# Laying the last layer's attention into its recurrence: a two-layer hybrid encoder on eight cores

## The chip, the cores and the metric

The kernel runs as one program on the 8 cores of one Trainium2 chip (two dies of four cores). The metric is the device time of the slowest core in microseconds, as the median of several runs; beside it stands a profile of one execution, read on its slowest core, core 5. PE is TensorE, DVE VectorE, ACT ScalarE, POOL GpSimd, SP the engine that issues the loads.

## What is computed

Two sequences of 512 tokens, width 1024, go through two equal layers and a final norm:

```python
h = rms_norm(x) @ w_in               # q, kv latents, rotary key, GDN q k v, z, a, b
mla = softmax(q k^T) v                # 8 heads of 64 + 32 rotary, q/k/v from latents
q, k, v = silu(conv3(qkv)); q, k = l2_normalize(q), l2_normalize(k)
for both directions, chunks of 64:    # gated delta rule, 8 heads of 64
    m = tril(k k^T * beta * decay);  u, w = (1 + m)^-1 (v*beta, k*beta*exp(g))
    v_new = u - w S;  o = q S + (q k^T * decay) v_new;  S = S * exp(g) + k^T v_new
y = concat(mla, rms_norm(o_fwd + o_bwd) * silu(z))
x = x + y @ w_out;  x = x + (silu(n(x) @ w_gate) * (n(x) @ w_up)) @ w_down
```

## The kernel before

Four cores hold one sequence, and each core has a block of 128 tokens of its own in it. In layer 0 every core computes all 512 tokens of its sequence. In layer 1 (LAST) keys, values and their latent are still computed for 512 tokens, but queries, z and what follows for the own block only. All products are in fp32 split into a high and a low half, three products each (high by high, low by high, high by low: L1845 to L1847, and L1816 to L1818 for the streamed weights of layer 1). ACT or POOL, DVE make the halves (split_1 L630, low_1 L1241).

Each engine's program is written out by hand as a sequence of waits and instructions; nothing reorders it. Where two jobs stand in one engine's queue, the second waits for the first, whatever it needs itself.

Layer 1 goes through these stages. (1) The projection: 20 tiles in the order ORDER, ten of 512 tokens (wide) and ten of the own block (narrow, 128 or 130 columns); convolution on DVE (L1484 to L1489), and side jobs put behind tiles by PE_BEHIND, ACT_BEHIND and DVE_BEHIND. (2) Beside it DVE inverts the 32x32 triangular blocks of all chunks and heads: by_problem transposes the Gram blocks (L1363), eliminate does 31 steps (L1377, L1382), ACT copies the result (inverse_copied), and inverse_back transposes it back (L1398). INV_AT says behind which tile which steps stand. (3) Q, K and V are projected up; the Q loop on DVE applies the rotary embedding (L1525 to L1529), with the last seven eliminations in between. (4) The own attention, attend_own, head by head: scores (PE L2159), maximum (DVE L1618), exp (ACT L836), softmax (DVE L1629, L1631), turn by transposes (PE L2174), copy (ACT L845), values (PE L2187), halves of the output (ACT L823, DVE L1539). Between them stand inverse_back and level5, the products that join the 32x32 blocks into 64x64 (PE L2209, L2221), and the keys transposed for the recurrence (PE L1932, ACT L691). (5) The recurrence, eight steps of 64 tokens for both directions d. A step has three groups of sixteen 64x64 products per direction (helper heads, L1932): ks from the state, v_new through the inverse, and the state update; DVE does ks, rest and st (L1662, L1666, L1674), ACT vn (L945), POOL kg and ssc. The last two steps also read out (helper two, L2250). keep_clock (L1803) puts products whose results nobody reads between the groups and into the attention. (6) The first OUT_EARLY blocks of w_out, the head norm, the other blocks, then the feed-forward part with its weights streamed through RAW_SLOTS buffers.

Layer 0 interleaves attention (512 queries) and recurrence already and has the same inverse.

The own block is picked by select_own (L1263, L1265): four operations multiply each block of the sequence by a 0 or 1 and add.

## Time and profile before

| | us |
|---|---|
| median of 3 runs (lowest, highest) | 1315.33 (1312.78, 1318.33) |
| the profiled execution: its time, its span | 1317.39, 1315.6 |
| spans of the eight cores | 1297.4 to 1315.6 |
| busy on core 5: PE, DVE, ACT, POOL | 1165.2, 574.8, 523.6, 437.7 |
| share of PE in the chain that ended last | 72% |

A row of a window gives the engines' busy time in it; a row of a group the instructions of one line; times in a timeline are from the span's start. Layer 1 runs from about 850 to the end.

### The profile page before, as it was taken

The numbers are of one execution on the slowest core, as the hardware profiler recorded it, in microseconds if no ns is written. First come the engines' busy times: TensorE is split into PE (matmuls) and PEld (weight loads), VectorE is DVE, ScalarE is ACT, GpSimd is POOL, SyncE is SP. The second block draws the span as 40 slices with busy tenths as digits, with TensorE's granted clock in tenths as the row PEclk, the third lists the DMA queues.
The fourth block names the chain that finished last, engine by engine and source line by source line (L and its number), as shares of the span: only waits on it lengthen the run. The fifth ranks groups of instructions, "written<-read, shape, count | busy, mean of one in ns | idle before, by whom it ended". The sixth has DMA issues, their size and how long they took to land.

```text
span 1315.6 us, 20547 instructions; the slowest of 8 cores (1297.4 to 1315.6 us)
## 1 busy us (share of the span) xinstructions
PE 1165.2 (89%) x8750; PEld 897.3 (68%) x8750; DVE 574.8 (44%) x871; ACT 523.6 (40%) x782; POOL 437.7 (33%) x281
## 2 busy tenths in 40 slices
PE   3999788799989799999999999778879767988998
PEld 1777575346657588888888877567768346867876
DVE  1446999745541200000000000365789641437876
ACT  3674337464332322222222122357333513126775
POOL 2543336103123545555454444446324101310000
PEclk9899899999999899989989999889876878998888
DMA  4122121000303132322323323212221001117984
GB/s 150 49 65 65 49 67 46 1 2 2 98 1 96 48 96 81 96 88 89 96 84 88 93 83 87 63 49 67 80 64 49 0 1 66 50 68 252 328 288 168
DMA packets 31851, 109.05 MB, mean 83 GB/s; under 512 B 3728, under 2 KB 3856, under 8 KB 31760
## 3 DMA queue, kind: packets, MB, share of 16 engines
q1 hardware_dynamic: 31760, 107.74, 26.2%
q8 instruction: 69, 1.13, 0.4%
q14 instruction: 22, 0.18, 0.0%
HBM read 107.20 MB, written 0.52 MB: 82 GB/s over the span
## 4 chain that ended last, share of the span: by engine, by line
PE 72%; DVE 16%; ACT 5%; issue 4%; POOL 3%; DMA 1%; SPq 0%; DVEq 0%; ACTq 0%; POOLq 0%
PE banks L1845 14%; PE banks L1846 14%; PE banks L1847 14%; PE banks L1932 5%; PE banks L1816 3%; PE banks L1817 3%; PE banks L1818 3%; PE banks L1803 2%; PE banks L2087 2%; PE banks L2071 2%; DVE TT L1398 2%; DVE INV_A L1363 2%; PE banks L2250 2%; PE banks L1809 1%; DVE banks L1382 1%
## 5 line engine op out<-in xcount | busy, mean ns | idle before, releaser
L1095 POOL TENSOR_TENSOR Wlo<-Wraw,Whi 128x1024 fp32r<-128x1024 f32 (+2 forms) x120 | 277.5, 2314 | 416.1 <-ACT Whi L637 416.1
L1845 PE MATMUL banks<-H_hi,Whi 128*128 128x512 f32 x656 | 278.1, 424 | 41.9 <-POOL H_lo L1081 15.2
L637 ACT ACTIVATE Whi<-Wraw 128x1024 fp32r<-128x1024 f32 (+2 forms) x120 | 123.4, 1029 | 406.4 <-PE banks L1847 406.3
L1846 PE MATMUL banks<-H_lo,Whi 128*128 128x512 f32 x656 | 270.4, 412 | 0.0
L1847 PE MATMUL banks<-H_hi,Wlo 128*128 128x512 f32 x656 | 270.0, 412 | 0.0
L1845 PEld LDWEIGHTS banks<-H_hi,Whi 128*128 128x128 f32 x656 | 133.0, 203 | 81.0 <-issue 37.1
L1846 PEld LDWEIGHTS banks<-H_lo,Whi 128*128 128x128 f32 x656 | 133.1, 203 | 29.0 <-issue 2.4
L1847 PEld LDWEIGHTS banks<-H_hi,Wlo 128*128 128x128 f32 x656 | 132.8, 202 | 28.7
L1727 DVE TENSOR_TENSOR tmp<-SG,banks 128x512 f32<-128x512 f32 x22 | 15.1, 687 | 238.5 <-PE banks L1847 238.5
L1710 DVE TENSOR_TENSOR X<-X,banks 128x512 f32<-128x512 f32 x16 | 11.0, 688 | 164.3 <-PE banks L1847 164.3
L1845 PE MATMUL banks<-A_hi,Whi 128*128 128x512 f32 x176 | 72.3, 411 | 0.0
L1846 PE MATMUL banks<-A_lo,Whi 128*128 128x512 f32 x176 | 71.4, 406 | 0.0
L1847 PE MATMUL banks<-A_hi,Wlo 128*128 128x512 f32 x176 | 71.4, 406 | 0.0
L1241 DVE TENSOR_TENSOR Wlo<-RAW,Whi 128x1024 fp32r<-128x1024 f32 x38 | 46.6, 1230 | 12.9 <-ACT Whi L630 12.6
L1241 DVE TENSOR_TENSOR W2lo<-RAW,W2hi 128x1024 fp32r<-128x1024 f32 x36 | 44.0, 1226 | 12.8 <-ACT W2hi L630 12.8
L1803 PE MATMUL banks<-C 128*128 128x128 f32 (+1 forms) x192 | 47.8, 364 | 0.9 <-DVE rest L1666 0.9
L630 ACT ACTIVATE Whi<-RAW 128x1024 fp32r<-128x1024 f32 x38 | 40.2, 1059 | 16.7 <-PE banks L1818 16.6
L583 ACT ACT_TABLE_LOAD x35 | 44.9, 1283 | 1.3 <-PEq L2467 0.7
L630 ACT ACTIVATE W2hi<-RAW 128x1024 fp32r<-128x1024 f32 x36 | 38.0, 1059 | 15.3 <-PE banks L1818 15.1
L1551 DVE TENSOR_REDUCE stat<-banks 128x1 f32<-128x512 f32 x32 | 22.1, 690 | 45.8 <-PE banks L2071 45.8
L1153 POOL MEMSET st<- 128x256 f32 x4 | 1.1, 312 | 119.1 <-PE banks L2187 84.1
L1845 PEld LDWEIGHTS banks<-A_hi,Whi 128*128 128x128 f32 x176 | 34.7, 197 | 8.2 <-issue 0.5
(265 smaller groups left out, 2106.3 us busy)
## 6 DMA issues: line engine op xcount, KB each, us to landing
Wraw<-w_gu SPq DMA_DIRECT2D x44, 512.0 KB, 3.5
RAW<-w_gu SPq DMA_DIRECT2D x44, 512.0 KB, 5.9
Wraw<-w_in SPq DMA_DIRECT2D x40, 512.0 KB, 3.5
RAW<-w_down SPq DMA_DIRECT2D x22, 512.0 KB, 5.5
Wraw<-w_down SPq DMA_DIRECT2D x16, 448.0 KB, 3.4
Wraw<-w_out SPq DMA_DIRECT2D x8, 512.0 KB, 3.5
Wraw<-w_down SPq DMA_DIRECT2D x8, 512.0 KB, 3.6
RAW<-w_out SPq DMA_DIRECT2D x8, 512.0 KB, 5.6
```

The source lines that it names most:

```text
L583: e.preload_act_table_set(name)
L630: e.activation(WHI[i % AHEAD], RAW1[i % RAW_SLOTS][:, :], ACT.Copy).then_inc(w_hi, 1)
L637: e.activation(Whi[:, slot, 0:width], Wraw[:, slot, 0:width], ACT.Copy).then_inc(w_hi, 1)
L1095: e.tensor_tensor(Wlo[:, slot, 0:width], Wraw[:, slot, 0:width], Whi[:, slot, 0:width].bitcast(F32), ALU.subtract).then_inc(w_lo, 1)
L1241: e.tensor_tensor(WLO[i % AHEAD], RAW1[i % RAW_SLOTS][:, :], WHI[i % AHEAD].bitcast(F32), ALU.subtract)\
L1803: e.matmul(dst, c("ones"), c("ones") if dst.shape[-1] == P else c("rope"), start=True, stop=True)
L1816: e.matmul(dst, act[0], w[0][:, at_c], start=first, stop=False)
L1817: e.matmul(dst, act[1], w[0][:, at_c], start=False, stop=False)
L1845: e.matmul(out_, w[0], a[0], start=first, stop=False)
L1846: e.matmul(out_, w[0], a[1], start=False, stop=False)
L1847: return e.matmul(out_, w[1], a[0], start=False, stop=last)
L1932: mm = e.matmul(dst[rows, q], lhs[rows, q], rhs[rows, q], start=True, stop=True)
```

## The change

Layer 1's tiles come in another order (K, V, latents, Q, z). The transposes of the inverse take all 128 partitions where they can; all 31 eliminations stand behind projection tiles, and inverse_back stands in the Q loop, the transposed keys in the K loop. Two heads of the own attention come ahead of the recurrence, the other six one per step inside it, in each engine's queue; the fills are gone. Four output blocks go into and behind steps 6 and 7, the splits of their weights into steps 4 to 7, loaded into ten RAW slots. The own block is copied at an address held in a register. The diff, cut to its core:

```diff
-RAW_SLOTS = 8
+RAW_SLOTS = 10
...
-INV = 10 + 2 * (HALF - 1)
+INV = 8 + 2 * (HALF - 1)
+BACK = 9
...
-         (PT_MISC, PT_K, PT_K + 1, PT_K + 2, PT_QLAT, PT_K + 3, PT_QLAT + 1, PT_KVLAT,
-          *(p + i for i in range(PAIRS) for p in (PT_Q, PT_V)), *range(PT_Z, W_IN)))
+         (PT_MISC, *range(PT_K, PT_K + PAIRS), *range(PT_V, PT_V + PAIRS), PT_KVLAT, PT_QLAT, PT_QLAT + 1,
+          *range(PT_Q, PT_Q + PAIRS), *range(PT_Z, W_IN)))
+OWN_FROM = 10
...
-             {2: (2,), 3: (3,), 4: (4,), 5: (5,), 6: (6,), 8: (8,), 9: (9,), 10: (10,), 12: (11,), 15: (14,), 18: (16,), 19: (18,)})
+             {2: (2,), 3: (3,), 4: (4,), 5: (5,), 6: (6,), 7: (8,), 8: (10,), 10: (18,), 12: (9,), 14: (11,), 17: (14,), 19: (16,)})
 ACT_BEHIND = ({**{t: (t,) for t in range(W_IN)}, 13: (13, LAT_Q), 17: (LAT_KV,)},
-              {0: (0,), 1: (1,), 2: (2, OWN_X), 3: (3,), 4: (4,), 5: (5,), 6: (6,), 8: (8,), 10: (10,), 12: (LAT_Q,), 14: (12,),
-               16: (15, LAT_KV), 19: (19,)})
+              {0: (0,), 1: (1,), 2: (2, OWN_X), 3: (3,), 4: (4,), 5: (5,), 6: (6,), 10: (19,), 11: (8,), 13: (10,), 15: (12, LAT_Q),
+               17: (LAT_KV,), 18: (15,), 19: (INV_OUT,)})
 DVE_BEHIND = ({**{t: (t,) for t in range(W_IN)}, 12: (LAT_Q,), 16: (16, LAT_KV)},
-              {0: (0,), 1: (1,), 2: (OWN_X,), 4: (4,), 5: (5,), 6: (6,), 7: (7,), 8: (8,), 9: (9,), 10: (10,), 11: (11, LAT_Q),
-               15: (13, LAT_KV), 17: (16,), 19: (17,)})
-
-LOW_LAT_Q, LOW_LAT_KV = 15, 18
+              {0: (0,), 1: (1,), 2: (OWN_X,), 4: (4,), 5: (5,), 6: (6,), 7: (7, 8), 8: (9, 10), 9: (OWN_V, 11), 14: (LAT_Q,),
+               16: (13, LAT_KV), 18: (K_ROPE,), 19: (16, 17)})
+
+LOW_LAT_Q, LOW_LAT_KV = (15, 17), (18, 19)
+OWN_STEPS = 6
...
-          {t: (3 * t - 36, 3 * t - 33) for t in range(12, W_IN)})
-INV_HEADS = 3 * W_IN - 36
+          {t: (4 * t - 40, min(4 * t - 36, HALF - 1)) for t in range(10, 18)})
+BEFORE_STEPS = 2
...
-                if i == 0:
+                if i < 2:
+                    e.wait_ge(w_lo, LAST * BLOCKS + B_OUT + i + 1)
+                elif i == 2:
+                    e.wait_ge(y5_psum, LAST * 2 + 2)
+                elif i == 6:
...
+                    elif t == INV_OUT:
+                        for half in range(2):
+                            inverse_copied(half)
...
+                        if last_layer:
+                            keys_turned(h // 2)
...
+                    for h in range(2):
+                        exp_own(h)
+                    for half in range(2):
+                        level5_between(half)
+                    turned_own(0)
+                    exp_own(2)
+                    for i in range(2):
+                        level5_result(i)
+                    turned_own(1)
...
+                if last_layer:
+                    for n in range(NCH):
+                        h = n + BEFORE_STEPS
+                        if h + 1 < HEADS:
+                            exp_own(h + 1)
+                        if n % 2 == 0:
+                            outputs_high(n // 2)
+                        if h < HEADS:
+                            turned_own(h)
+                        for d in range(2):
+                            g, q = gdn_of[L][d], gs[d]
+                            e.wait_ge(q["vn_psum"], it * NCH + n + 1)
+                            e.activation(g["vn"][:, :, :], pairs(bank[d][:, 0:SW]), ACT.Copy).then_inc(q["vn_ready"], 1)
+                        if n >= 4:
+                            split_1(B_OUT + n - 4)
+                        if n == NCH - OWN_CH:
+                            own_outputs()
...
-                def select_own(dst, src_block, sem_, n0):
-
-                    for i, b in enumerate((1, *(b for b in range(PER_SEQ) if b != 1))):
-                        to, own = dst(b), OC[0:dst(b).shape[0], O_SEL + b:O_SEL + b + 1]
-                        if i:
-                            e.wait_ge(sem_, n0 + i)
-                            e.scalar_tensor_tensor(to, src_block(b), own, to, ALU.mult, ALU.add).then_inc(sem_, 1)
-                        else:
-                            e.tensor_scalar(to, src_block(b), own, None, ALU.mult).then_inc(sem_, 1)
-
-                def halo(b):
-
-                    left, right = int(b > 0), int(b < PER_SEQ - 1)
-                    return slice(b * OWN - left, (b + 1) * OWN + right), slice(1 - left, 1 + OWN + right)
-
                 def own_x_normalised():
-                    select_own(lambda b: XO[:, :, halo(b)[1]], lambda b: X[:, :, halo(b)[0]], own_x, 0)
-                    select_own(lambda b: RO[:, halo(b)[1]], lambda b: rstd[:, halo(b)[0]], own_x, PER_SEQ)
-                    e.wait_ge(own_x, 2 * PER_SEQ)
+                    e.tensor_copy(XO[:, :, 1:1 + OWN], X[:, :, bass.ds(own_at, OWN)]).then_inc(own_x, 1)
+                    e.tensor_copy(RO[:, 1:1 + OWN], rstd[:, bass.ds(own_at, OWN)]).then_inc(own_x, 1)
+                    for i, near in enumerate((before_own, after_own)):
+                        edge = slice(i * (OWN + 1), i * (OWN + 1) + 1)
+                        e.tensor_scalar(XO[:, :, edge], X[:, :, bass.ds(near, 1)], OC[:, O_HALO + i:O_HALO + i + 1], None,
+                                        ALU.mult).then_inc(own_x, 1)
+                        e.tensor_copy(RO[:, edge], rstd[:, bass.ds(near, 1)]).then_inc(own_x, 1)
+                    e.wait_ge(own_x, OWN_STEPS)
...
-                    for p in range(2):
-                        for b in range(2):
-                            rows = quad(p, b)
-                            e.wait_ge(kk_ready, it * 8 + 8)
-                            dst = INV_A[rows, d, :, :]
-                            if d:
-                                dst = dst.rearrange("p r c -> p c r")
-                            e.transpose(dst, KK[rows, d, :, cols_of(b)].rearrange("p u i -> p i u")).then_inc(inv_step, 1)
+                    e.wait_ge(kk_ready, it * 8 + 8)
+                    for i, (rows, b) in enumerate(((slice(0, P), 0), (quad(0, 1), 1), (quad(1, 1), 1))):
+                        if i:
+                            e.wait_ge(inv_step, it * INV + 3 * d + 1)
+                        dst = INV_A[rows, d, :, :]
+                        if d:
+                            dst = dst.rearrange("p r c -> p c r")
+                        e.transpose(dst, KK[rows, d, :, cols_of(b)].rearrange("p u i -> p i u")).then_inc(inv_step, 1)
...
-                    d, p, b = i // 6, i // 3 % 2, i % 3
-                    rows = quad(p, d if b == 2 else b)
-                    if b < 2:
-                        dst = TT[d][rows, :, cols_of(b)]
+                    if i < 6:
+                        d, part = i // 3, i % 3
+                        rows = quad(part - 1, d) if part else slice(0, P)
+                        dst = TT[d][rows, :, cols_of(d if part else 1 - d)]
                     else:
+                        d = int(i > 6)
+                        rows = quad(i - 7, 1) if d else slice(0, P)
                         dst = TN[rows, :, :]
-                        tmp_free(L_Y)
+                        if d:
+                            e.wait_ge(tt_ready, it * BACK + 7)
+                        else:
+                            tmp_free(L_Y)
...
-                    if INV_HEADS + h < HALF - 1:
-                        eliminate(INV_HEADS + h)
+                    inverse_back(h)
...
+                    softmax_own(0)
+                    maximum_own(2)
+                    softmax_own(1)
+                    for i in range(2, 4):
+                        level5_result(i)
+                    maximum_own(3)
...
-                    buf = n % 2
+                    buf, h = n % 2, n + BEFORE_STEPS
+                    if h < HEADS:
+                        softmax_own(h)
...
+                    if h + 2 < HEADS:
+                        maximum_own(h + 2)
+                    if n % 2 == 0:
+                        outputs_low(n // 2)
+                    if n >= 5:
+                        low_1(n - 5)
...
+                def turn_own(h):
+
+                    h0 = it * HEADS * 4 + h
+                    e.wait_ge(prob_ready, h0 + 1)
+                    if h >= 2:
+                        e.wait_ge(pt_ready, h0 - 1)
+                    for k in range(4):
+                        mm = e.transpose(bank[4 + h % 2][:, k * P:(k + 1) * P], PEXP[:, h % 2, k * P:(k + 1) * P], c("eye"))
+                    mm.then_inc(pt_psum, 1)
+                    if h + 2 < HEADS:
+                        scores_own(h + 2)
+
+                def values_own(g):
+
+                    odd, hp = g % 2, g // 2
+                    e.wait_ge(pt_ready, it * HEADS * 4 + g + 1)
+                    if g == 0:
+                        e.wait_ge(kt_ready, it * 4 + 5)
+                    elif hp >= 2:
+                        e.wait_ge(ylo_ready, it * PAIRS + hp)
+                    for k in range(4):
+                        mm = e.matmul(pv_bank(hp)[64 * odd:64 * odd + 64, 0:OWN], PRJ[:, V_SLOTS[k], g * DV:(g + 1) * DV],
+                                      PT[:, k, odd * OWN:(odd + 1) * OWN], start=k == 0, stop=k == 3)
+                    mm.then_inc(pv_done[odd], 1)
...
+                    level5_first()
+                    turn_own(0)
+                    level5_second()
+                    values_own(0)
+                    turn_own(1)
+                    values_own(1)
...
-                        if fill and q % 2 == 0:
-                            keep_clock(bank[b][:, q * CH:q * CH + P], 1)
...
-                    st, buf = it * NCH + n, n % 2
-                    fill = 2 if n == 0 or n >= PER_SEQ else 1
+                    st, buf, h = it * NCH + n, n % 2, n + BEFORE_STEPS
 
                     for d in range(2) if n else ():
                         g, q = gdn_of[L][d], gs[d]
                         chunk = (NCH - 1) - n if d else n
                         e.wait_ge(q["state_new"], st + 1)
-                        keep_clock(bank[4 * d][:, 0:P], fill)
-                        heads(pairs(bank[4 * d][:, 0:SW]), raw(PT_K, source(L, d, chunk)), g["st"][:, buf, :, :])\
+                        heads(pairs(bank[d][:, 0:SW]), raw(PT_K, source(L, d, chunk)), g["st"][:, buf, :, :])\
                             .then_inc(q["ks_psum"], 1)
+
+                    if h < HEADS:
+                        turn_own(h)
 
                     for d in range(2):
                         g, q = gdn_of[L][d], gs[d]
...
                         if n:
                             e.wait_ge(q["rest_ready"], it * (NCH - 1) + n)
                             e.wait_ge(q["vn_ready"], st)
-                        keep_clock(bank[4 * d + 1][:, 0:P], fill)
-                        heads(pairs(bank[4 * d + 1][:, 0:SW]), TT[d][:, chunk * PAIRS:(chunk + 1) * PAIRS, :], rest)\
+                        heads(pairs(bank[d][:, 0:SW]), TT[d][:, chunk * PAIRS:(chunk + 1) * PAIRS, :], rest)\
                             .then_inc(q["vn_psum"], 1)
+
+                    if h < HEADS:
+                        values_own(h)
+                    elif n < NCH - 1:
+                        out_block(n + BEFORE_STEPS - HEADS)
...
-                for k in range(OUT_EARLY) if last_layer else ():
-                    out_block(k)
-                head_sums(8, 4, SQO1 if last_layer else SQO, 2, tokens(L, PT_Q))
+                        if n == NCH - OWN_CH:
+                            e.wait_ge(ylo_ready, it * PAIRS + PAIRS + 1)
+                        two(read_bank(d), g["st"][:, buf, :, :], QG1[:, d, source(L, d, chunk) - NCH, :, :],
+                            g["vn"], DTB[:, d, chunk, :, :]).then_inc(q["o_psum"], 1)
+
                 if last_layer:
+                    out_block(1)
+                    out_block(2)
+                    e.wait_ge(head_sq, it * 12 + 9)
+                    e.matmul(bank[2], c("ones_pair"), SQO1[:, :, :].rearrange("p k t -> p (k t)"), start=True, stop=True)\
+                        .then_inc(head_sum, 1)
+                    out_block(3)
```

## Rows read from the trace of the kernel before

**Rows 1.** Windows: start:end length, busy (count) PE, PEld, DVE, ACT, POOL, clock, DMA, GB/s

```profile
265.00:438.00 173.00, 162.40 (x1972) 105.37 (x1972) 71.33 (x166) 69.55 (x134) 42.41 (x42) 1.00 0.14 44
...
931.00:1008.30 77.30, 64.48 (x445) 58.44 (x446) 72.67 (x105) 31.61 (x49) 31.72 (x16) 0.71 0.23 69
...
1035.65:1110.50 74.85, 51.75 (x817) 34.38 (x817) 28.98 (x44) 18.42 (x38) 0.56 (x2) 0.82 0.01 1
1110.50:1172.84 62.34, 61.44 (x995) 50.33 (x992) 21.30 (x45) 9.40 (x21) 18.64 (x28) 1.00 0.22 78
1172.84:1196.50 23.66, 16.63 (x80) 13.60 (x76) 16.79 (x25) 12.93 (x18) 2.13 (x4) 0.86 0.66 208
```

**Rows 2.** Groups of PE, 1035.6 to 1110.5: busy, mean ns, idle before, releasers

```profile
L2187 PE MATMUL banks<-PT,PRJ 128*64 128x128 f32 x64 | 11.0, 328 | 8.8 <-DVE H_lo L1539 6.6 <-ACT PT L845 2.1
...
L2174 PE MATMUL banks<-C,PEXP 128*128 128x128 f32 x32 | 6.3, 333 | 7.9 <-DVE PEXP L1631 7.9
...
L2209 PE MATMUL banks<-tmp,KK 32*32 32x32 f32 x256 | 2.8, 198 | 2.4 <-issue 2.4
L2221 PE MATMUL banks<-TT,Y 32*32 32x32 f32 x256 | 2.6, 193 | 1.5 <-issue 1.5
```

**Rows 3.** Timeline of PE: start, us, instruction, [idle before <-releaser]

```profile
1020.84 0.66 PE L1845 MATMUL banks<-KVN_hi,Whi 128*64 128x512 f32 x1
...
1055.16 0.66 PE L2174 MATMUL banks<-C,PEXP 128*128 128x128 f32 x4 [2.71 <-DVE PEXP L1631]
1055.66 1.02 PE L2159 MATMUL banks<-KH,QH 96*128 96x512 f32 x2
...
1075.75 1.09 PE L2187 MATMUL banks<-PT,PRJ 128*64 128x128 f32 x8
...
1124.10 0.68 PE L1932 MATMUL banks<-st,PRJ 64*64 64x64 f32 x16
1124.71 0.49 PE L1803 MATMUL banks<-C 128*128 128x128 f32 x2
1125.13 0.68 PE L1932 MATMUL banks<-st,PRJ 64*64 64x64 f32 x16
...
1130.56 0.68 PE L1932 MATMUL banks<-st,PRJ 64*64 64x64 f32 x16
```

**Rows 4.** Groups of DVE by form, 853 to 1022.2

```profile
L1363 DVE STREAM_TRANSPOSE INV_A<-KK 32x1024 f32<-32x1024 f32 x8 | 16.6, 2081 | 0.2
...
L1502 DVE TENSOR_TENSOR KR<-PRJ,C 32x512 f32<-32x512 f32 x1 | 0.7, 685 | 0.0
```

**Rows 5.** Timeline of DVE

```profile
930.91 0.75 DVE L1484 TENSOR_SCALAR PRJ<-banks,PAR 128x512 f32<-128x512 f32 x1 [6.71 <-PE banks L1847]
```

**Rows 6.** Waits of PE, 28 to 330: sum, count, longest

```profile
PE banks L1845 <- DVE PRJ L1489: 8.0, 2, 7.8
```

**Rows 7.** Windows: a narrow tile, a wide tile, narrow tiles, Gram products (two)

```profile
905.22:908.11 2.89, 2.89 (x29) 2.89 (x26) 0.00 (x0) 0.00 (x0) 0.00 (x0) 1.00 0.00 0
925.13:930.87 5.74, 5.74 (x30) 4.78 (x27) 0.00 (x0) 0.00 (x0) 0.00 (x0) 1.00 0.01 3
983.50:1001.20 17.70, 17.68 (x106) 17.25 (x105) 17.04 (x26) 7.69 (x11) 8.37 (x4) 0.50 0.25 75
...
919.70:923.62 3.92, 3.92 (x80) 3.92 (x82) 3.74 (x7) 1.95 (x5) 1.85 (x1) 0.56 0.66 180
923.62:925.20 1.58, 1.58 (x55) 1.51 (x51) 0.58 (x1) 0.00 (x0) 0.00 (x0) 1.00 0.56 228
```

**Rows 8.** Groups of DVE in the Q loop, 1008.2 to 1022.3 (14.1 us)

```profile
L1382 DVE TENSOR_TENSOR banks<-banks,INV_T 128x350 f32<-128x350 f32 (+6 forms) x7 | 2.7, 391 | 0.2
```

**Rows 9.** Groups of ACT, 1035.6 to 1110.5

```profile
L691 ACT ACTIVATE KN<-banks 128x512 f32<-128x512 f32 x4 | 2.4, 598 | 31.5 <-PE banks L1932 31.5
```

**Rows 10.** Groups of DVE, 1035.6 to 1110.5

```profile
L1631 DVE TENSOR_SCALAR PEXP<-PEXP,stat 128x512 f32<-128x512 f32 x8 | 3.9, 486 | 0.3
```

**Rows 11.** Groups of DVE, 1172.8 to 1198

```profile
L1241 DVE TENSOR_TENSOR W2lo<-RAW,W2hi 128x1024 fp32r<-128x1024 f32 x6 | 7.3, 1224 | 3.1 <-ACT W2hi L630 3.1
```

More of the change, by code:

```diff
@@ L127 @@
 NPAR = 50
[L131 removed]
+O_AT, O_HALO, O_OWN, O_MASK, O_ROPE = 0, 3, 5, 7, PER_SEQ + 7
 NOWN = O_ROPE + OWN
@@ L180, in own_constants @@
     m = np.zeros((P, NOWN), np.float32)
-    m[:, O_SEL + block] = 1
+    places = np.array([block * OWN, max(block * OWN - 1, 0), min((block + 1) * OWN, S - 1)], np.int32)
+    m[:, O_AT:O_AT + 3] = places.view(np.float32)
+    m[:, O_HALO] = block > 0
+    m[:, O_HALO + 1] = block < PER_SEQ - 1
     for r0 in (0, ROW_B):
@@ L296, in build @@
         SQO1 = take("SQO1", [P, 4, OWN])
-        raw_k = [take(f"RAW1_{i}", [P, BW]) for i in range(3)]
+        raw_k = [take(f"RAW1_{6 + i}", [P, BW])[:, :] for i in range(3)]
         pos = region + PT_QLAT * S
-        raw_k += [take("RAW1_3", [P, BW])]
+        raw_k += [take("RAW1_9", [P, BW])[:, :]]
         A1_hi = take("A1_hi", [P, NF, OWN], F32R)
@@ L307, in build @@
         pos = x_at
-        RAW1 = raw_k + [take(f"RAW1_{4 + i}", [P, BW]) for i in range(4)]
+        RAW1 = [Wraw[:, i, :] for i in range(2)] + [take(f"RAW1_{2 + i}", [P, BW])[:, :] for i in range(4)] + raw_k
         assert len(RAW1) == RAW_SLOTS
@@ L804, in _ @@
                         values_turned(OWN_PAIR)
-                if last_layer:
-                    for half in range(2):
-                        inverse_copied(half)
                 e.wait_ge(krope_parts, it * 3 + 3)
@@ L1021, in _ @@
                     split_attn(m0 + TMPS, k)
-            for b in range(B_OUT + 2, B_GU1 + AHEAD):
+            for b in range(B_OUT + AHEAD, B_GU1 + AHEAD):
                 split_1(b)
@@ L1107, in beta_masks, with zero_inverse @@
                     e.tensor_tensor(DTB[:, d, chunks(h), :, :], col, mask, ALU.mult).then_inc(mask_ready, 1)
+                def zero_inverse(after):
+                    e.wait_ge(tile_ready, t0 + after)
+                    for d in range(2):
+                        e.memset(TT[d][:, :, :], 0.0).then_inc(tt_zero, 1)
                 wait_x(e, it, 0)
@@ L1116, in _ @@
                             .then_inc(own_h, 1)
+                    if b == OWN_FROM + 3 and last_layer:
+                        zero_inverse(OWN_FROM)
                     if 5 <= b < 9:
@@ L1128, in _ @@
                     low_w(W_IN + j, j, BW)
-                e.wait_ge(tile_ready, t0 + W_IN)
-                for d in range(2):
-                    e.memset(TT[d][:, :, :], 0.0).then_inc(tt_zero, 1)
+                if not last_layer:
+                    zero_inverse(W_IN)
                 for b in range(2):
@@ L1466, in behind, with rotate_key @@
                         own_x_normalised()
+                def rotate_key():
+                    r0, r1 = KR[64:96, 0, :], KR[64:96, 1, :]
+                    e.tensor_tensor(r0, PRJ[64:96, PT_MISC, :], c("rope", slice(64, 96)), ALU.mult).then_inc(krope_parts, 1)
+                    e.tensor_tensor(r1, PRJ[96:128, PT_MISC, :], c("rope", slice(96, 128)), ALU.mult)\
+                        .then_inc(krope_parts, 1)
+                    e.wait_ge(krope_parts, it * 3 + 2)
+                    e.tensor_tensor(r0, r0, r1, ALU.add).then_inc(krope_parts, 1)
                 for t in range(W_IN):
@@ L1533, in _ @@
                     e.tensor_copy(KH[96:128, :, :], KR[64:96, 0:1, :].to_broadcast([ROPE, HEADS, S])).then_inc(krope_ready, 1)
-                for i in range(4) if last_layer else range(4, 8):
+                for i in range(HEADS, BACK) if last_layer else range(4, 6):
                     inverse_back(i)
@@ L1569, in attend @@
                         bias(0, b + 2)
-                    if g == 1:
-                        inverse_back(8 + j)
+                    if g == 1 and j < 3:
+                        inverse_back(6 + j)
                     if g >= 2 and j == 1:
@@ L1733, in _ @@
                     normalise_attn(X[:, k, :], GAIN[:, L + 1, k:k + 1], n0 + SUMS, l0 + SPLITS, k)
-            for i in range(2, KD + AHEAD):
+            for i in range(AHEAD, KD + AHEAD):
                 low_1(i)
@@ L2304, in _ @@
                         e.wait_ge(q["kg_ready"], it * (NCH - 1) + n + 1)
-                        keep_clock(bank[4 * d + 2][:, 0:P], fill)
-                        heads(pairs(bank[4 * d + 2][:, 0:SW]), g["kg"][:, buf, :, :], g["vn"]).then_inc(q["su_psum"], 1)
+                        heads(pairs(bank[d][:, 0:SW]), g["kg"][:, buf, :, :], g["vn"]).then_inc(q["su_psum"], 1)
                     for d in range(2) if n >= NCH - OWN_CH else ():
@@ L2363, in _ @@
             l0, b0 = LAST * SPLITS, LAST * BLOCKS
-            for k in range(OUT_EARLY, KD):
+            for k in range(4, KD):
                 out_block(k)
```

343 lines of the change are left out of this document (160 added, 183 removed).

## The prediction

> **What bounds the kernel now.** I read the page first. TensorE (PE) is busy for 89% of the span and carries 72% of the chain that ended last, so a gain has to come from a stretch where PE waits or where its work only fills time. The change is in layer 1, with side effects in layer 0. I therefore cut layer 1 into stretches by their first and last instructions and asked for each engine's busy time in them [rows 1]. From 931 to 1008 VectorE (DVE) is the bound: 72.67 of 77.3 us. From 1035.65 to 1110.5 nothing is full. PE has 51.75 of 74.85 us, DVE 28.98, ScalarE (ACT) 18.42. From 1110.5 to 1172.84 PE shows 61.44 of 62.34, though every second of its jobs there is a fill of keep_clock. The groups of PE in the own attention [rows 2] show why nothing is full: the values wait 8.8 us for DVE and ACT, the transposes 7.9 us for the softmax. It is one head after another, each going round four engines: 74.85/8 = 9.4 us a head. In the recurrence [rows 3] eight steps do the same with another chain. One step takes 1130.56 - 1124.10 = 6.46 us, made of six groups of sixteen products at 0.61 (1124.10 to 1124.71) and six fills at 0.42 (1124.71 to 1125.13). Fills are thus 2.5 us of a step. So there are two chains that each leave PE free, and the change lays one over the other.
>
> **Layer 0.** by_problem goes from eight 32-partition transposes to six, of which two have 128 partitions. One costs 2.08 us [rows 4]. No row has a wide one. A gain below 2.08 is excluded, since it writes no fewer elements per partition; four times as much, 8.3, is the other end. I take 2.08, as an operation's time goes with the elements per partition: 32x512 costs 0.69 [rows 4] and 128x512 costs 0.75 [rows 5]. These transposes hold up the convolution that PE waits 7.8 us for [rows 6], so two fewer save 4.2. inverse_back goes from twelve to nine; three are 6.2 us of DVE, partly under attention, and I count half. Sum **-7** (-4 to -12).
>
> **Layer 1's projection.** The new ORDER puts K and V first. From tile 2 on, seven wide tiles at 5.74 run up to the last V convolution instead of five wide and three narrow at 2.89 [rows 7]: 40.2 - 37.4 = +2.8. The Gram products of K then lose the cover of a narrow tile (2.89) and find a wide convolution, three operations at 0.75, ahead of K's normalisation: +5.1. After such a wait PE runs at half clock for a while: 3.92 us at a granted 0.56, nearly all at the lower of its two levels (1.2 instead of 2.4 GHz) [rows 7], cost about 1.7. So the convolution that begins at 930.91 [rows 5] begins 9.6 later, at 940.5. Behind it DVE's 72.67 us lose three wide convolutions (6.75), two transposes (4.2) and three select operations (2.3), and gain the last seven eliminations, 2.7 [rows 8] and the same again for their products, 5.4: 64.8. With the idle 4.6 of before and two copies of the inverse, now ahead of the loop, by ACT at twice 1.2 (double the 0.60 of 512 elements [rows 9]), the Q loop begins at 1012.3 (before 1008.3).
>
> In that loop a head's rope costs (14.1 - 5.4)/8 = 1.09, 14.1 being the loop's DVE stretch [rows 8]. Each head now also carries a transpose of the inverse, 2.08, so the first K tile comes 7 x 3.17 = 22.2 later, at 1034.5 instead of 1020.84 [rows 3]. The K loop gains five key copies of 0.60 [rows 9] and loses the wait for the inverse copies, 1.9: +1.1. Sum 13.7 + 1.1 = **+14.8** (0 to +20; 0 if the reordered tiles hide all this under DVE).
>
> **Own attention.** Of 74.85 us remains: two scores 2.0; the first product of level 5 at 2.8 + 2.4; a turn (four transposes 0.5, 1055.16 to 1055.66, and the next score 1.0); the second product 2.6 + 1.5; then values 1.1, turn 1.5, a copy 0.6, values 1.1 [rows 2, 3]. That is 17.1, so **-57.7** (-50 to -60, by waits of up to 8 left in it). ACT's copies of level 5 and the first two softmaxes lie under these. Where did the other 6 heads go? Into the recurrence.
>
> **Recurrence.** A step now holds six groups (3.7), a turn (1.5) and values (1.1): 6.3, and no fill. The 2.6 of attention take the place of 2.5 of fill. I add 0.6 of stall: at the head of DVE's queue stands a softmax (0.49 for its long part [rows 10]), and ks, rest and the state wait behind it, as PE does behind them. So 6.9. Step 0 lacks two groups: 5.7. Steps 1 to 5: 34.5. Step 6 has an output block of six products (24 take 5.74, so 1.4) and the read-out of both directions, four groups' worth of products (2.4), in place of attention: 3.7 + 1.4 + 2.4 + 0.6 = 8.1. The read-out uses the banks of the values and waits for outputs_low of the last pair, which DVE does ahead of that step's state. Step 7 has four groups, the read-out and, with nothing to cover them, DVE and ACT (about 1.9): 6.8. Sum 55.1 against 62.34: **-7.2** (-12 to +25, the upper end by rival B). POOL's kg and ssc keep their places; its zeroing moves earlier, where it is idle.
>
> **Tail.** Three of the low halves of w_out, at 1.22 each [rows 11], move from 1172.84 to 1196.5 [rows 1] into steps 5 to 7, where DVE has room: **-3.7** (-1 to -5).
>
> **Costed at nothing.** The own block by register: copies replace select chains. Own x is hidden by PE's third tile (5.74), the gates by the rest of the projection; uncovered, each operation less would be a gain of up to 0.75. The three register loads stand at DVE's start, where it waits for x; uncovered, at 0.7 apiece like a small operation [rows 4], they cost 2. The RAW loads start earlier and stand in SP's queue behind other waits. They are hidden as the splits, not the loads, set the tail, and in the recurrence the DMA engines are busy for 0.22 of the time [rows 1]; if a load came late, the tail would lose its 3.7. What follows the tail isn't touched.
>
> **Sum.** -7 + 14.8 - 57.7 - 7.2 - 3.7 = -60.8. The profiled run took 1317.4 us (span 1315.6), 2.1 above the median of 1315.33. So 1256.6, and against the median **1255 us**, own range 1241 to 1270.
>
> **Rivals.**
> A. The projection isn't later. For it: DVE, not PE, set that stretch, and it loses work. Against it: the transposes in the Q loop are in sequence with the rope. Without the 14.8: **1240**.
> B. The recurrence falls to 1.2 GHz, with the fills gone. Groups of 64x64 products at the low level take 3.92/80 = 0.049 each against 1.58/55 = 0.029 [rows 7], 1.7 times as long: 6.3 becomes 10.6, and 7.5 such steps give +32: **1287**. For it: PE busy with narrow tiles for 17.68 of 17.7 us stayed at 0.50 [rows 7]. Against it: such 64x64 groups alone brought the clock from 0.56 to 1.00 in 923.62 to 925.20, and layer 0 interleaves attention and recurrence at 1.00 from 265 to 438 [rows 1, 7]. The Trainium skill, page "TensorE: Matmul & The Clock Gate", section "Part 4: PE-mode transpose", says that the full clock does not engage for transpose work. By that rule the turns that replace the fills would keep nothing up, and the result would be B's 1287; layer 0's 1.00, with transposes in it, speaks against it here.
> C. A 128-partition transpose costs 8.3. Then layer 0 pays 12.5 for two (6.2 more each) in by_problem and half of 18.7 for three in inverse_back, layer 1 12.5 and 18.7: +53, **1308**. Against it: the two rows of 0.69 and 0.75.
> D. The other side: the two chains wait for each other. PE's queue holds values behind ACT's copy of the turned scores, and the state update behind values; ACT's copy of the new values stands behind exp and the turned copy, DVE's ks behind softmax. If a step thereby takes a full round of both, it is 9.4 + 6.46 = 15.9. It decides at 6.9 + 60.8/6 = 17 us a step: above that the kernel is slower (at 19, 12 us more than 6.9 in six steps, **1327**). Against it: the attention's job in each queue waits on one issued half a step or more earlier, and even with the inverse's transposes, which move out, DVE has (28.98 + 21.30)/8 = 6.3 and ACT (18.42 + 9.40)/8 = 3.5 us a step to do [rows 1].
>
> **Chances.** My forecast 0.52, A 0.15, B 0.15, C 0.05, D 0.13 (0.03 still faster, 0.03 the same, 0.07 slower). Half a percent, 6.6 us, is about what a measurement of this kernel can tell from no change. C lies at that edge (0.03 faster, 0.02 the same). Faster 0.88, same 0.05, slower 0.07. The range 1236 to 1290 takes in A and B and leaves out C and D, 0.18.
>
> **What the changed profile would show.** In layer 0, PE's wait for the convolution near 3.6 instead of 7.8, and transposes of 2.1. In layer 1, the first K tile some 14 us later after the layer's start, with transposes between the ropes. From the first score to the first step about 17 us. Steps of about 6.9 at clock 1.00 without keep_clock, and softmax rows between ks and st. If steps are above 10 with clock 0.5, B; with clock 1.00 and PE waiting for ACT or DVE, D. The forecast is wrong most easily in the step's stall, 0.6, which counts seven times, and in the +14.8, worked from three guesses about order.

## The result, and the profile after

The changed kernel takes 1257.1 us (median of 4 runs, 1256.16 to 1260.79) against 1315.2: a ratio of 0.9555, interval 0.9529 to 0.958. The forecast was 1255, 1236 to 1290. Beside a later set of runs, on another chip, it took 1259.9 (1257.2 to 1261.9) against 1316.4. On the chip of experiments 5 to 8 executions of one kernel lie up to 5% apart, as cores of one die show a lower granted clock in some of them.

The first table is worked from the traces: the time from the first PE instruction of a stretch to that of the next, as the median of the eight cores of one execution. The changed kernel has two profiles, from two chips. "Attention" runs from the first own score to the first step, the recurrence from there to its last read-out product.

| stretch | before | changed | changed, second profile | forecast of the change | second profile less before |
|---|---|---|---|---|---|
| layer 0, first tile to first score | 198.0 | 195.0 | 192.6 | | -5.4 |
| layer 0, attention and recurrence | 150.3 | 155.3 | 146.0 | -7 with the row above | -4.3 |
| layer 1, projection to first Q tile | 160.4 | 166.8 | 166.3 | +4.0 | +5.9 |
| Q loop | 15.8 | 23.8 | 23.8 | +9.7 | +8.0 |
| K loop | 14.7 | 19.4 | 19.3 | +1.1 | +4.6 |
| attention | 74.7 | 24.5 | 25.4 | -57.7 | -49.3 |
| recurrence | 60.1 | 45.6 | 45.1 | -7.2 | -15.0 |
| tail, to the feed-forward part | 26.4 | 24.1 | 23.4 | -3.7 | -3.0 |
| all of these | | | | -60.8 | -58.5 |
| feed-forward part and end | 115.8 | 107.9 | 114.6 | 0 | -1.2 |

Windows of the changed kernel on its slowest core, core 7 (columns as in [rows 1]): Q loop, K loop, attention, recurrence, tail, feed-forward.

```profile
993.00:1019.43 26.43, 19.33 (x177) 17.85 (x177) 22.19 (x30) 10.36 (x19) 4.35 (x3) 0.50 0.13 37
1019.43:1040.14 20.71, 18.85 (x196) 12.31 (x196) 5.46 (x6) 13.44 (x20) 3.55 (x5) 0.70 0.08 27
1040.14:1066.13 25.99, 16.73 (x554) 11.43 (x551) 7.56 (x16) 8.79 (x17) 3.65 (x6) 0.73 0.29 84
1066.13:1112.33 46.20, 42.70 (x914) 35.38 (x913) 28.09 (x68) 17.00 (x38) 14.82 (x22) 1.00 0.26 82
1112.33:1135.80 23.47, 15.65 (x68) 11.96 (x68) 17.70 (x20) 11.91 (x16) 0.00 (x0) 0.93 0.67 200
1135.80:1254.00 118.20, 108.89 (x418) 89.36 (x418) 86.44 (x90) 78.35 (x96) 0.00 (x0) 0.80 0.74 241
```

The third and fourth answer to the third and fourth of [rows 1]. The recurrence runs at clock 1.00 with PE busy for 42.70 of 46.20 us, and no fill is in it. One of its steps on PE (start, us, instruction):

```profile
1075.36 1.15 PE L2005 MATMUL banks<-st,PRJ 64*64 64x64 f32 x32
1076.54 0.66 PE L2265 MATMUL banks<-C,PEXP 128*128 128x128 f32 x4
1077.03 1.02 PE L2255 MATMUL banks<-KH,QH 96*128 96x512 f32 x2
1077.98 1.15 PE L2005 MATMUL banks<-rest,TT 64*64 64x64 f32 x32
1079.06 1.09 PE L2279 MATMUL banks<-PT,PRJ 128*64 128x128 f32 x8
1080.08 1.15 PE L2005 MATMUL banks<-vn,kg 64*64 64x64 f32 x32
```

The next step begins at 1081.28, 5.92 us later; the steps on either side take 5.93, the two behind them, which have no next score to do, 5.60. Each row begins nearly where the one ahead of it ends, so the step is PE's own work. Two groups side by side take 1.08 us (1077.98 to 1079.06), 0.54 each, not the 0.61 of [rows 3].

The waits of PE from the Q loop to the first step (line, what it waited for: sum, times, longest):

```profile
PE banks L1918 <- DVE sq L1570: 7.2, 4, 1.9
PE banks L2303 <- issue: 6.0, 1, 6.0
PE banks L2291 <- issue: 2.5, 1, 2.5
```

The first is the Q loop's wait for the ropes behind the transposes. The second, 6.0 us inside the second product of level 5, is 1.5 in [rows 2]. Layer 0's wait for the convolution, 7.8 in [rows 6], is now

```profile
PE banks L1918 <- DVE PRJ L1538: 4.6, 1, 4.6
```

and the transposes of VectorE in layer 1, by form (busy, mean ns), cost the same at 32 and at 128 partitions:

```profile
L1396 DVE STREAM_TRANSPOSE INV_A<-KK 32x1024 f32<-32x1024 f32 x4 | 8.3, 2078 | 0.1
...
L1396 DVE STREAM_TRANSPOSE INV_A<-KK 128x1024 f32<-128x1024 f32 x2 | 4.2, 2082 | 0.0
```

### The profile page after: what moved, and what is told of

Same layout as the page of the kernel before. It is cut to its first block, busy times and chain, and to the rows that moved or that the text cites. A ratio compares the mean times of both kernels' runs of the same rounds, so it can differ in the third digit from the quotient of the medians.

```text
span 1254.3 us, 20121 instructions; the slowest of 8 cores (1224.9 to 1254.3 us)
## 1 busy us (share of the span) xinstructions
PE 1123.6 (90%) x8552; PEld 865.1 (69%) x8552; DVE 549.2 (44%) x844; ACT 526.7 (42%) x779; POOL 436.3 (35%) x277
## 4 chain that ended last, share of the span: by engine, by line
PE 72%; DVE 16%; ACT 4%; issue 3%; POOL 3%; DMA 1%; SPq 0%; DVEq 0%; ACTq 0%; POOLq 0%
PE banks L1918 14%; PE banks L1919 14%; PE banks L1920 14%; PE banks L2005 6%; PE banks L1889 3%; PE banks L1891 3%; PE banks L1890 3%; PE banks L2167 3%; PE banks L2183 3%; DVE banks L1415 2%; DVE INV_A L1396 2%; DVE INV_T L1410 2%; PE banks L1882 2%; PE banks L2328 2%; PE banks L2203 1%
## 5 line engine op out<-in xcount | busy, mean ns | idle before, releaser
L1918 PE MATMUL banks<-H_hi,Whi 128*128 128x512 f32 x656 | 271.0, 413 | 35.6 <-POOL H_lo L1123 16.8
L1919 PE MATMUL banks<-H_lo,Whi 128*128 128x512 f32 x656 | 263.2, 401 | 0.0
L1920 PE MATMUL banks<-H_hi,Wlo 128*128 128x512 f32 x656 | 262.3, 400 | 0.0
L1918 PEld LDWEIGHTS banks<-H_hi,Whi 128*128 128x128 f32 x656 | 127.6, 194 | 74.2 <-issue 28.3
L1918 PE MATMUL banks<-A_hi,Whi 128*128 128x512 f32 x176 | 70.3, 399 | 0.0
L1533 DVE TENSOR_SCALAR PRJ<-banks,PAR 128x512 f32<-128x512 f32 (+1 forms) x24 | 16.3, 681 | 67.6 <-PE banks L1920 67.6
L1285 DVE TENSOR_TENSOR Wlo<-RAW,Whi 128x1024 fp32r<-128x1024 f32 x30 | 36.6, 1222 | 13.2 <-ACT Whi L658 13.2
L2167 PE MATMUL banks<-KH,QH 128*128 128x512 f32 x64 | 41.1, 730 | 0.7 <-ACT PEXP L894 0.7
L1273 DVE SCALAR_TENSOR_TENSOR tmp<-X,GAIN,rstd 128x512 f32<-128x512 f32 x16 | 21.2, 1361 | 40.4 <-ACT rstd L629 32.1
L1919 PEld LDWEIGHTS banks<-A_lo,Whi 128*128 128x128 f32 x176 | 33.1, 188 | 8.3 <-issue 0.5
L1882 PE MATMUL banks<-sq,C 128*128 128x512 f32 x48 | 24.8, 652 | 15.7 <-ACT sq L620 15.7
```

The source lines that it names most:

```text
L1882: e.matmul(ss_bank[:, :], ones, sq[:, slot, :], start=first, stop=last).then_inc(sq_used, 1)
L1918: e.matmul(out_, w[0], a[0], start=first, stop=False)
L1919: e.matmul(out_, w[0], a[1], start=False, stop=False)
L1920: return e.matmul(out_, w[1], a[0], start=False, stop=last)
L2167: e.matmul(bank[2 + b % 2][:, :], QH[:, b // 4, (b % 4) * P:(b % 4 + 1) * P], KH[:, b // 4, :], start=True, stop=True).then_inc(sc_ready, 1)
```

## The experiments

The first four runs share a chip and the runs of the kernel before (median 1315.9), the next four another (1321.1), the last four a third (1316.4). The changed kernel itself was timed again beside the last four only; the others are held against its first result. On the second chip the stretches of the profiled executions decide.

**1. Is the wait in level 5 due to the loads?** The one edit to the changed kernel is on SP's queue:

```diff
                 elif i == 2:
-                    e.wait_ge(y5_psum, LAST * 2 + 2)
+                    e.wait_ge(x5_psum, LAST * 2 + 2)
```

> The changed kernel with one wait of SP's queue altered: loads 2 to 5 of w_out start when the second product of level 5 is done, not the first. Theory: the 6.0 us in which PE waits inside that second product (put down to issue; 1.5 before the change) come from four loads of 512 KB that start at that moment and stand ahead of what PE's own instruction stream needs. Then the wait falls to 1.5 to 2.5 us, the stretch from the first score to the first step goes from 26.0 to about 21.5, and the time from 1257 to about 1253. Rival: PE's issue of 256 tiny products stalls by itself, whatever the DMA does: the wait stays near 6 and the time at 1257. A later load may also come too late for the split in step 4: the tail would then grow by up to 2 us.

Measured: 1253.8 us. The same waits:

```profile
PE banks L2303 <- issue: 2.4, 2, 2.1
PE banks L2291 <- issue: 2.2, 1, 2.2
```

From the first score to the first step 20.7 us instead of 24.5 (medians of the cores), the tail unchanged (24.4). The longest wait is 1.7 to 2.4 us on the eight cores instead of 4.1 to 6.5: the loads cause it. The time alone, 3.3 us less with runs from 1239 to 1266, would not show it.

The traces also say what the loads delay. The DMA queue that the profile calls instruction (q8) fetches 16 KB at a time, and in the two products of level 5 PE begins again 2.2 to 3.3 us after such a fetch has begun, on every core, here and in the changed kernel. With the later loads the fetch that ends the wait begins 3.4 to 3.7 us after the one ahead of it, in the changed kernel 5.4 to 8.0. On its core 7 none begins between 1047.69 and 1055.69, while packets of the loads run from 1048.62 to 1057.90, and PE goes on at 1058.09. So the wait is for PE's supply of instructions. That the fetch is late because it stands behind the loads' packets fits these times, but no run moved it by itself.

**2. The transposes out of the Q loop.**

```diff
-                    inverse_back(h)
...
-                for i in range(HEADS, BACK) if last_layer else range(4, 6):
+                for i in range(BACK) if last_layer else range(4, 6):
                     inverse_back(i)
```

> The changed kernel with the nine transposes of inverse_back taken out of the Q loop and put behind it, under the K loop, where VectorE is idle for 16.4 us. Theory: each of the first seven heads gives back 2.1 us of VectorE, but PE's own 1.54 us a head at 1.20 GHz and the rope's 1.1 limit it: from the first Q tile to the first K tile about 16 us as before the change instead of 24.4, the transposes end (9 times 2.1, 18.6 us) just ahead of level 5, and the time falls by 6 to 8, to about 1250. Rival: the transposes only move the wait: level 5 waits for them by as much as the K loop gained, and the time stays at 1257.

Measured: 1249.4 us. Q loop 13.5 us instead of 23.8, K loop 16.8 instead of 19.4, attention 27.8 instead of 24.5, as level 5 now waits for the last transposes (0.4 to 2.6 us by core) and the granted clock of the stretch is 0.62 to 0.75 instead of 0.72 to 0.85. On core 2, its slowest:

```profile
PE banks L2302 <- issue: 6.3, 1, 6.3
PE banks L2290 <- issue: 2.6, 1, 2.6
PE banks L2290 <- DVE tmp L1436: 1.3, 1, 1.3
```

So the +8 of the Q loop was the price of the place, not of the work.

**3. Fills back into the recurrence.** `keep_clock(bank[d][:, 0:P], 2)` ahead of each of the six groups.

> The changed kernel with keep_clock's fills put back ahead of each of the six groups of a step, two products each. Theory: the steps of 5.93 us are PE's own work at full clock without a wait worth naming, so each fill of 0.42 us adds itself: 2.5 us a step, 17 to 19 us in all, about 1275, with the granted clock at 1.00 in both. Rival (the prediction's B): the attention's products don't hold the clock up, and fills pay for themselves: same or faster.

Measured: 1282.5 us, 25 more than the changed kernel and not 18; the recurrence takes 70.3 us instead of 45.6. Steps take 9.79 us, 3.86 more for six fills of two, 0.64 each; I had taken 0.42, the price of a single fill. PE has no gap left in the recurrence, and the clock was 1.00 without them (core 1):

```profile
1066.11:1136.45 70.34, 70.34 (x1071) 59.24 (x1071) 29.52 (x68) 16.86 (x39) 13.96 (x22) 1.00 0.16 48
```

**4. The interleaving undone.** Each engine's part of heads 2 to 7 in a loop ahead of the steps; on PE:

```diff
                     turn_own(1)
                     values_own(1)
+                    for h in range(2, HEADS):
+                        turn_own(h)
+                        values_own(h)
...
-                    if h < HEADS:
-                        turn_own(h)
...
-                    if h < HEADS:
-                        values_own(h)
-                    elif n < NCH - 1:
+                    if HEADS <= h and n < NCH - 1:
```

> The changed kernel with the interleaving alone undone: heads 2 to 7 of the own attention run one after another ahead of the recurrence, as heads 0 and 1 do; all else stays, no fills. Theory: a head alone costs about 7 to 8 us (four engines in turn), six of them 45; the steps without attention and fills lose at most the 2.55 us of it that PE spent and keep their chain, 4.5 to 5 us: 45 less 6 times 1.2, so about +38, 1295, more if the clock falls in the attention or in the steps. Rival (the prediction's D): the two chains gain nothing from each other: within 10 us of 1257.

Measured: 1265.6 us, 8 more than the changed kernel and not 38. The attention takes 41.2 us instead of 24.5, the recurrence 36.4 instead of 45.6: +16.7 - 9.2 = +7.5. Two heads and a step on PE, and the two windows:

```profile
1066.86 0.66 PE L2270 MATMUL banks<-C,PEXP 128*128 128x128 f32 x4 [0.74 <-DVE PEXP L1674]
1067.35 1.02 PE L2260 MATMUL banks<-KH,QH 96*128 96x512 f32 x2
1068.31 1.09 PE L2284 MATMUL banks<-PT,PRJ 128*64 128x128 f32 x8
1069.94 0.66 PE L2270 MATMUL banks<-C,PEXP 128*128 128x128 f32 x4 [0.55 <-DVE PEXP L1674]
...
1091.95 1.37 PE L2010 MATMUL banks<-st,PRJ 64*64 64x64 f32 x32
1093.82 1.47 PE L2010 MATMUL banks<-rest,TT 64*64 64x64 f32 x32 [0.49 <-DVE rest L1728]
1095.12 1.33 PE L2010 MATMUL banks<-vn,kg 64*64 64x64 f32 x32
```

```profile
1038.98:1081.02 42.04, 28.45 (x627) 19.39 (x624) 14.41 (x37) 15.21 (x32) 3.65 (x6) 0.83 0.18 52
1081.02:1117.44 36.42, 32.00 (x840) 27.76 (x839) 22.19 (x47) 10.96 (x23) 13.91 (x22) 1.00 0.29 93
```

A head alone takes 3.1 to 3.3 us, not 9.4: with two heads in flight the engines overlap by themselves. A step alone takes 4.34 us (1091.95 to 1096.29), with one gap of 0.49, and keeps clock 1.00. So neither chain left much of PE free once it ran without fills and without the work moved out of it. Most of the gain must have another source, and the next three look for it in the kernel before.

**5. The kernel before without fills in the recurrence.** `fill = 0`, and the read-out's fill off.

> The kernel before with one edit: no fills of keep_clock in the recurrence and its read-out; the own attention stays ahead of it as it was. Theory (from the run with the attention ahead, whose steps without fills took 4.34 us at clock 1.00): the fills, not the lack of overlap, made the steps 6.46 to 7.65 us long. From the first step to the end of the read-out 60 us become about 37, and the time falls by about 23, to 1292. Rival (the prediction's reading): fills only took time in which PE waited for the chain, so without them the steps stay above 6 us or fall to 1.20 GHz: within 8 us of before.

Measured: 1306.9 us against 1321.1. The recurrence takes 38.1 us instead of 60.1; steps 2 to 4 take 4.1 to 4.35, as in experiment 4, the first and the last ones more. The other stretches of layer 1 up to the feed-forward part stay within 1.5 us. The time shows 14 of these 22 us. Attention and recurrence on core 0, the slowest:

```profile
1045.14:1121.44 76.30, 54.84 (x821) 35.13 (x821) 28.89 (x44) 19.02 (x39) 1.68 (x4) 0.78 0.02 7
1121.44:1163.43 41.99, 32.24 (x834) 28.38 (x833) 20.60 (x45) 8.81 (x20) 18.41 (x27) 0.96 0.36 106
```

The fills set the length of the steps: 22 us for a clock that the groups hold nearly alone (0.96 here, 0.95 to 1.00 on the eight cores).

**6. The kernel before with the inverse's transposes ahead of the attention.** `range(4)` behind the Q loop becomes `range(12)`, and the pairs between the softmaxes go.

> The kernel before with one edit: the eight transposes of inverse_back that stood between the softmaxes of the own attention run ahead of it, behind the Q loop and partly under the K loop; fills, level 5 and key transposes stay. Theory: in the attention each pair of transposes held up the next softmax by 4 us. VectorE then needs 12 times 2.08 = 25 us behind the Q loop, about 12 of them past the first score, and the heads after that take 4 to 5 us instead of 9.4. From the first score to the first step 77 us become 55 to 62, the time falls by 15 to 22. Rival: a head needs its 9 us for the round through four engines anyway: the 12 us of VectorE are then added, and the kernel is slower by up to 12.

Measured: 1325.7 us against 1321.1; the attention takes 73.0 instead of 74.7. My theory of this run fell: PE's wait for the softmax is now one piece at its head,

```profile
PE banks L2171 <- DVE PEXP L1631: 11.3, 1, 11.3
...
PE banks L2184 <- DVE H_lo L1539: 2.5, 2, 1.3
```

where [rows 2] had 7.9 for the softmax and 6.6 for the halves. The two together were 14.5 us and are 13.8; the rest of the stretch is as long as it was.

**7. Both, and no fills in the attention either.**

> The kernel before with both of these edits, and without the fills in the own attention too: no interleaving, no new order of tiles, narrow transposes, select_own, early loads as before. Theory: these removals hold most of what the change gained. From the first score to the first step 77 us become about 48, the recurrence 60 become 37: the time falls by 45 to 52, to about 1268. Rival: without interleaving and without fills PE sits at 1.20 GHz in the attention and in the steps, and half of the gain is lost: 1290.

Measured: 1298.7 us against 1321.1; attention 68.2 us, recurrence 39.7. The theory, 45 to 52 us, missed: 22 by the time, 27 by the two stretches. The attention's fills were worth 5 us (73.0 in experiment 6 less 68.2). What then makes 68.2 against the 41.2 of experiment 4 is read from its trace: 15.3 us of wait for the first softmaxes behind twelve transposes, and five groups of key transposes on PE of 1.8 to 2.7 each, 10.3. The rival isn't excluded for the attention: its granted clock is 0.67 to 0.77 here and 0.80 to 0.91 in experiment 4. How much of the difference each of these makes, no run separates. On core 1:

```profile
PE banks L2167 <- DVE PEXP L1631: 15.3, 3, 13.2
```

**8. Both improvements of the changed kernel**, experiments 1 and 2 together, on two chips.

> The changed kernel with both improvements: loads 2 to 5 of w_out behind the second product of level 5, and inverse_back behind the Q loop. Theory: the two act in different places (first K tile 8 to 10 us earlier; PE's wait for issue 4 us shorter), so they add: 12 us less than the changed kernel, about 1245 against 1257. Rival: level 5 waits for the last transposes by as much as the loads gave back, and only the larger of the two shows, about 1249.

> The version with the later loads and the inverse's transposes behind the Q loop, again, beside the changed kernel on one chip. Theory: the stretches of the first two looks add, 12 to 15 us less than the changed kernel. Rival: within 6 us of it.

Measured: 1238.9 us against 1321.1, and 1244.4 against 1316.4, where the changed kernel took 1259.9: 15.5 less. They add, within what the runs can tell.

**9. The changed kernel again**, for that comparison.

> The changed kernel itself, timed beside the three that follow on the same chip. Both theories: about 0.955 of the kernel before, 1257.

Measured: 1259.9, 0.957 of before. Its second profile is in the table.

**10. Narrow transposes only.** Each of 128 partitions becomes four of 32, with the counts of the semaphores raised to match.

```diff
-                    for i, (rows, b) in enumerate(((slice(0, P), 0), (quad(0, 1), 1), (quad(1, 1), 1))):
+                    for i, (rows, b) in enumerate((*((quad(p, c_), 0) for p in range(2) for c_ in range(2)),
+                                                   (quad(0, 1), 1), (quad(1, 1), 1))):
```

> The changed kernel with each transpose of 128 partitions done as four of 32, in both layers, at the same places: by_problem has six more, inverse_back nine more. Theory: a transpose costs 2.08 us whatever its partitions, so layer 0's projection ends 8 to 12 later and layer 1's Gram stretch 6 to 12 later; in the Q loop, six more give 12.5 (three heads get four transposes), and three more behind it are hidden under the K loop: 25 to 35 in all, about 1287. Rival: VectorE's wide transposes are hidden behind PE, which sets both stretches: under 8.

Measured: 1323.6 us, 64 more and twice what I expected. Next to nothing of it is hidden: layer 0's first stretch grows by 21 us, its attention by 12, layer 1's projection by 10.6 and its Q loop by 19.1. Fifteen more transposes in each layer are 31 us, 62 in both. PE's longest wait for the convolution in layer 0 is 12.0 us (columns: sum, times, longest):

```profile
PE banks L1922 <- DVE PRJ L1542: 14.9, 2, 12.0
```

**11. The first product of level 5 waits only for what it reads.** On the version of experiment 8:

```diff
-                for i in range(BACK) if last_layer else range(4, 6):
+                for i in (6, 7, 8, *range(6)) if last_layer else range(4, 6):
...
-                    e.wait_ge(tt_ready, it * BACK + BACK)
+                    e.wait_ge(tt_ready, it * BACK + (3 if last_layer else BACK))
...
+                        if half == 0:
+                            e.wait_ge(tt_ready, it * BACK + BACK)
```

> As the version with both improvements, and the three transposes that the first product of level 5 reads run first of the nine; that product waits for these three alone, the second for all. Theory: the 1.3 to 2.6 us that PE waited for the last transpose ahead of level 5 go, about 2 us less than the version with both. Rival: the second product then waits for the same transposes, and nothing is gained.

Measured: 1241.9 us (1239.4 to 1258.5), 18 less than the changed kernel on its chip, 74.5 less than before. Against experiment 8 there it is 2.5 us less, which is within the spread of the runs; the attention shows it, 19.8 us instead of 22.4. What PE waits for there is

```profile
PE banks L2290 <- issue: 2.5, 1, 2.5
PE banks L2304 <- issue: 2.0, 1, 2.0
```

## Why the prediction was right, and where it wasn't

The total came out at -58 against -61. Steps of both signs missed under it, attention and recurrence by about 8 us each, and that they cancel is luck. So is part of the agreement in time: in the first profile, from an execution of 1256.2 us, the stretches that the change touches gained 45.9 us and not 58.5, and the feed-forward parts, which it doesn't touch, took about 22 us less.

- **Layer 0, -7:** -9.7 in the second profile; the wide transpose costs 2.08 as taken, and the wait left is 2.7 to 4.7 us by core in the second profile and 4.6 in the first, where 3.6 was forecast. In the median of the first profile the two stretches gained nothing. The clock goes with it: 0.81 in the row below from the changed kernel's core 7, 0.93 on core 5 before; cores 4 and 5, at 0.97, took 7 to 8 us less than the median before.

```profile
150.00:265.00 115.00, 104.86 (x816) 68.41 (x815) 94.98 (x147) 58.45 (x97) 43.60 (x24) 0.81 0.13 38
```

- **Projection and Q loop, +13.7:** +13.9. The wait for the normalised K was 6.0, and the ropes waited behind the transposes. Rival A fell. Experiment 2 shows the Q loop's part to be avoidable.
- **K loop, +1.1:** +4.6. The step that failed is "gains five key copies of 0.60": it counted what ACT does and left out PE's key transposes, five groups of 1.3 to 2.0 us, which stand in PE's queue between the tiles.
- **Attention, -57.7:** -49.3. The step that failed is in the part costed at nothing: the loads "are hidden". They start at the moment when PE enters the second product, and cost 4 us there (experiment 1). The rest is put down to half clock at the head of the stretch (0.73 over it on core 7) and to step 0's turn of 1.4 us, which the table's cut leaves in the attention; neither was tried.
- **Recurrence, -7.2:** -15.0. Two terms were too large: a group at 0.61 (0.54 without a fill beside it) and the stall of 0.6 (0.2 here: 5.92 less three pairs of 1.08, a turn of 1.44 and values of 1.02). The forecast also cut the stretch 2.3 us earlier (62.34 before, 60.1 in the table); in lengths it had 55.1 where 45.6 was measured. DVE's softmax didn't hold up the chain. Rivals B and D fell: clock 1.00, and 5.93 us a step where 17 would have decided.
- **Tail, -3.7:** -3.0.
- **The reading of the gain:** "two chains that each leave PE free, and the change lays one over the other" is the sentence that the runs refute in size. Laying them over one another is worth 7.5 us (experiment 4), of 64 that attention and recurrence lost together. The forecast let the attention take the place of the fills and so had the sum; it took the fills for cover that costs nothing, but they alone cost 22 us of the 60 (experiment 5). The 9.4 us of a head were no round through four engines either, but also transposes of the inverse, key transposes, level 5 and fills in its queues: a head alone takes 3.1 to 3.3. The change moved these out; the Q and K loops pay 12.6 for it. With 22 and 5 us for the fills, this moved work is left with about 30 of the 64; that part is read from the traces, as no run moved it alone to where the change puts it.

Rival C fell by the 2082 ns of its row; experiment 10 shows what it would have been, in kind: at the changed kernel's places nearly every transpose of the inverse is on the path. Experiment 2 shows a place where most are not.

What stays open: the feed-forward parts aren't touched, and yet their times change by core and execution. From w_out to the down projection, layer 0 took 309 to 323 us before and 306 to 307 in the changed kernel's first profile; layer 1's part took 114 to 116 and then 105 to 119. In that profile core 5 runs 20 us of it at clock 1.00 and core 7, of the same die, at 0.81, both with the DMA engines full (first core 5, then core 7):

```profile
1160.00:1180.00 20.00, 20.00 (x92) 16.24 (x91) 18.95 (x21) 16.98 (x22) 0.00 (x0) 1.00 1.00 341
```

```profile
1160.00:1180.00 20.00, 20.00 (x81) 16.55 (x80) 16.83 (x19) 14.92 (x20) 0.00 (x0) 0.81 1.00 322
```

The Trainium skill, page "TensorE: Matmul & The Clock Gate", section "Part 1: The HAM clock gate", says that a current limit takes the whole die to 13/16 of its clock once three of its cores run dense products. The 0.81 agrees in size. That cores 6 and 7 have it and cores 4 and 5 have 1.00 doesn't agree with "the whole die", if they were in this stretch at one moment; each window counts from its own core's start, and the profiles don't show these starts against each other. In the second profile the split does go by die: the same stretch of layer 0 took 306 us on cores 0 to 3 and 322 on cores 4 to 7. What decides between the cores wasn't tried.

## What to carry to other kernels

Before two chains are laid over one another, time each alone without its fills: here each ran well by itself, and the fills and the work between them were most of the cost. Of a step that is moved, count what it does on every engine and queue, PE's transposes and SP's loads too; a transfer that is hidden as a transfer can still hold up an engine that runs through hundreds of tiny products. Put an engine's long operations where that engine idles (here under the K loop), not between the operations that another one waits for.

## What the hardware showed

Groups of 64x64 products held the granted clock at 1.00 with no fill: alone, with a gap of 0.49 us in every step of 4.34 (experiment 4), and with transposes, scores and values between them, in steps of 5.93 (the changed kernel). By the rule of the Trainium skill that the prediction weighs (page "TensorE: Matmul & The Clock Gate", section "Part 4: PE-mode transpose"), the turns in place of the fills would have brought 1287. The trace has clock 1.00, and the time is 1257; but as the groups hold the clock without the transposes too, these runs don't show whether transposes would hold it up. A block transpose of VectorE, 1024 fp32 elements in each partition, took 2.08 us at 32 and at 128 partitions alike. Four loads of 512 KB lengthened PE's wait for issue in 256 products of 32x32 from about 2 to 4.1 to 6.5 us, and with it the distance of two fetches on the instruction queue from 3.4 to 3.7 us to 5.4 to 8.0.
